# Two stacked transformer blocks: the expert tables streamed whole and multiplied densely, instead of gathered row by row

## The chip, the cores and the metric

The kernel runs on one core of a Trainium2 chip. The metric is the time of one execution on the device, in microseconds (us). All data are 32-bit floats. Engines: PE (TensorE), DVE (VectorE), ACT (ScalarE), POOL (GpSimd) and SP, which only issues DMAs here.

## The reference

256 tokens (plus 16 meta tokens in the first block) of width D = 1024 pass through two blocks. The first block is a mixer (windowed attention beside a complex diagonal state space model), a projection, and then a layer of experts:

```
q = hc @ w_query                            # 8 heads x 256
s1, s2 = scores of q against 128 + 128 keys # per head
v1, i1 = top_k(s1, 16);  v2, i2 = top_k(s2, 16)
sc, ci = top_k(v1[:, None] + v2[None, :], 16)
idx = i1[ci // 16] * 128 + i2[ci % 16]      # 16 of 16384 experts
g = softmax(sc)
act = gelu(peer_u[idx] . hc) * g
out = sum over heads and k of act * peer_v[idx]
```

So each token takes 8 x 16 = 128 of the 16384 experts. `peer_u` and `peer_v` are 16384 x 1024 each, 67.1 MB each. The second block is an even layer (dilated and differential attention) and an odd layer (block and compressed attention), each with an input projection of about 4000 columns and an output projection of 1024.

## The kernel before

Tokens are two tiles of 128 (T = 0, 1). Engines run their own programs in the order in which the code issues them; the code is written as generators whose steps are issued in turns (`steps`, `side_by_side`, `beside`, `paced`), and semaphores join the engines. Dense weights pass through a ring of 3 slots of 2 MB (`Weights`, L87): SP loads chunk i as soon as the last product that uses chunk i - 3 is done.

The order is: mixer of tile 0, with much of tile 1's projections beside it; `close_mixer(0)` (L1058), which finishes the residual, transposes it with PE and scales it by the norm's gain; `query(0)` (L1136); then `Peer` (L1247). For each of the 256 pairs (tile, head, k) POOL issues an indirect DMA that fetches, for 128 tokens, the row of u and of v (8 KB a token, `gathers`, L1487). DVE multiplies the u half with the tokens and sums (L1426), ACT applies gelu and the share and makes a diagonal matrix (L1464 to L1471), and PE adds diagonal times v half into PSUM as four products of 64 x 64 (L1486). DVE also chooses the experts of later heads between rows (`choose`, L1382). The number of slots for rows in SBUF decides how far the gathers run ahead.

While the rows come, `rest` issues attention, mixer, `close_mixer` and `query` of tile 1, and from n = 140 of 256 on `ahead` issues the whole second block of tile 0 ("lane 0") at 2.35 of its steps a row. After the last row tile 1 ("lane 1") passes through the second block alone. A lane's input projection (`project`, L1793, products at L1825) issues one product a step and is woven with the attention `stream` (L1996); lane 0 has a second bank for it (`spare`), and lane 1 inherits one of lane 0's banks. The output projection is at L1696, L1732 and, for lane 0, L1825.

## Time and profile before

| | us |
|---|---|
| median of 3 runs | 1171.27 |
| lowest, highest | 1170.03, 1173.71 |
| the profiled execution, from its first to its last instruction | 1174.8 |
| PE busy | 955.4 |
| DVE busy | 733.2 |
| ACT busy | 535.4 |
| POOL busy | 297.2 |
| mean DMA rate | 337 GB/s, 395.36 MB in all |

The profile is of one execution. Its time is its span; the page gives no time around it. Busy time is the time in which an engine had an instruction in it, and matmuls overlap in the record, so their mean duration is longer than their distance from start to start; a rate is best read from a run of them in the timeline. Line numbers are those of the kernel before.

### The profile page before, as it was taken

What the parts mean: (1) busy time and instruction counts of PE and PEld (TensorE: products, weight loads), DVE (VectorE), ACT (ScalarE), POOL (GpSimd) and SP (SyncE); (2) the same over time, 40 slices, a digit from 0 to 9 for tenths busy, and PEclk for the clock granted to TensorE, in tenths of its full rate; (3) what the DMA queues carried; (4) which work ended last, traced back from release to release, by engine and by line L of the source; (5) the groups of instructions that cost most, each with busy time, mean ns of one, the idle gap of its engine ahead of it and who ended that gap; (6) DMA issues with size and microseconds to landing.
All of it is one profiled execution on the core that took longest, in us unless ns stands there. A gap on an engine that the chain in (4) does not pass through costs nothing.

```text
span 1174.8 us, 14173 instructions
## 1 busy us (share of the span) xinstructions
PE 955.4 (81%) x4746; PEld 422.0 (36%) x4746; DVE 733.2 (62%) x2006; ACT 535.4 (46%) x1409; POOL 297.2 (25%) x298
## 2 busy tenths in 40 slices
PE   4998987866767578775798977898877799999998
PEld 4765532212222222221133332223333234554564
DVE  5876665689998575557745656656667742342353
ACT  5332259733424534434564654464674732322231
POOL 0000222353444343333332223333223610000000
PEclk9898997787877888887798988999897799999998
DMA  8044898899999999999999997999998987637630
GB/s 316 12 177 153 351 391 306 324 399 388 407 380 370 426 421 425 423 422 421 415 418 425 426 424 295 424 423 419 425 424 334 421 318 299 223 144 298 233 144 19
DMA packets 51881, 395.36 MB, mean 337 GB/s; under 512 B 5808, under 2 KB 10544, under 8 KB 11616
## 3 DMA queue, kind: packets, MB, share of 16 engines
q0 software_dynamic: 37536, 270.91, 56.8%
q1 hardware_dynamic: 13696, 122.83, 26.1%
q8 instruction: 38, 0.62, 0.2%
q10 hardware_dynamic: 576, 0.72, 0.2%
q14 instruction: 35, 0.29, 0.1%
HBM read 393.38 MB, written 1.05 MB: 336 GB/s over the span
## 4 chain that ended last, share of the span: by engine, by line
PE 47%; DVE 20%; DMA 16%; ACT 12%; issue 4%; POOL 1%; SPq 0%; DVEq 0%; ACTq 0%
PE bank L1825 16%; DMA expert_rows<-in_peer_uv,peer_idx 15%; PE bank L1486 9%; DVE expert_rows L1426 7%; PE bank L1155 4%; ACT L1555 3%; PE bank L2098 2%; ACT L1464 2%; PE bank L2057 2%; DMA x_res<-in_x 2%; PE bank L708 1%; DVE r L970 1%; PE bank L1696 1%; PE bank L1732 1%; PE bank L412 1%
## 5 line engine op out<-in xcount | busy, mean ns | idle before, releaser
L1486 PE MATMUL bank<-expert_rows,peer_diag 64*64 64x512 f32 x2048 | 328.5, 731 | 132.1 <-ACT peer_diag L1471 126.3
L1501 POOL DMA_INDIRECT expert_rows<-in_peer_uv,peer_idx x256 | 284.0, 1109 | 553.7 <-PE bank L1486 504.2
L1426 DVE CUSTOM_DVE_ANT_0 expert_rows<-expert_rows,HN 128x1024 f32<-128x1024 f32 x256 | 309.4, 1221 | 103.9 <-DMA expert_rows<-in_peer_uv,peer_idx 100.9
L1825 PE MATMUL bank<-w_ring,b_xt 128*128 128x512 f32 (+1 forms) x576 | 278.4, 610 | 3.4 <-DVE b_xt L1626 3.4
L1464 ACT ACTIVATE peer_dots<-peer_dots 128x1 f32<-128x1 f32 x256 | 51.5, 201 | 329.9 <-DVE peer_dots L1426 328.7
L1486 PEld LDWEIGHTS bank<-expert_rows,peer_diag 64*64 64x64 f32 x2048 | 63.2, 150 | 311.1 <-ACT peer_diag L1471 235.3
L1825 PEld LDWEIGHTS bank<-w_ring,b_xt 128*128 128x128 f32 x576 | 101.7, 195 | 137.9 <-issue 131.2
L1471 ACT ACTIVATE peer_diag<-peer_eyes,peer_dots 128x64 f32<-128x64 f32 x256 | 89.0, 348 | 8.8 <-PE bank L1486 0.5
L1555 ACT ACT_TABLE_LOAD x58 | 74.4, 1283 | 20.9 <-DMA cols<-in_cols 5.5
L1465 ACT ACTIVATE peer_dots<-peer_dots,peer_ex 128x1 f32<-128x1 f32 x256 | 75.4, 295 | 8.3
L1464 ACT ACT_TABLE_LOAD x51 | 65.4, 1283 | 1.9 <-DVE peer_dots L1426 0.9
L1155 PE MATMUL bank<-w_ring,xt 128*128 128x512 f32 (+1 forms) x160 | 61.5, 531 | 0.0
L1909 DVE TENSOR_REDUCE b_hs<-b_sq 128x8 f32<-128x512 f32 (+1 forms) x16 | 10.4, 653 | 69.7 <-ACT b_sq L1856 69.7
L2182 ACT ACTIVATE b_s<-b_s,b_mn 128x128 f32<-128x128 f32 (+3 forms) x96 | 39.1, 419 | 26.8 <-DVE b_mn L2123 26.6
L2123 DVE CUSTOM_DVE_ANT_0 b_s<-bank,alibi 128x128 f32<-128x128 f32 (+1 forms) x80 | 24.4, 353 | 29.5 <-PE bank L2057 25.6
L1155 PEld LDWEIGHTS bank<-w_ring,xt 128*128 128x128 f32 x160 | 29.9, 196 | 35.1 <-issue 33.7
L2604 POOL DMA_DIRECT2D out<-x_res x4 | 2.3, 564 | 136.4 <-DVE x_res L1752 110.8
L2073 PE MATMUL bank<-ident,b_s 128*128 128x128 f32 (+2 forms) x124 | 22.0, 301 | 11.9 <-DVE b_pT L2138 11.2
L2138 DVE COPY b_pT<-bank 128x512 f32<-128x512 f32 (+2 forms) x28 | 17.6, 630 | 20.3 <-PE bank L2073 13.0
L1850 ACT ACTIVATE b_raw<-bank,b_ss 128x512 f32<-128x512 f32 (+1 forms) x16 | 10.5, 654 | 38.2 <-PE bank L1825 38.2
L2073 PEld LDWEIGHTS bank<-ident,b_s 128*128 128x128 f32 (+2 forms) x124 | 16.2, 152 | 32.0 <-issue 14.7
L1022 POOL COPY last<-r 128x2 f32<-128x2 f32 x16 | 3.0, 187 | 88.9 <-DVE r L970 88.9
(408 smaller groups left out, 1159.2 us busy)
## 6 DMA issues: line engine op xcount, KB each, us to landing
w_ring<-in_w_in_e SPq DMA_DIRECT2D x16, 2048.0 KB
w_ring<-in_w_in_o SPq DMA_DIRECT2D x14, 2048.0 KB
w_ring<-in_w_query SPq DMA_DIRECT2D x8, 2048.0 KB
w_ring<-in_w_out SPq DMA_DIRECT2D x4, 2048.0 KB
w_ring<-in_w_out_e SPq DMA_DIRECT2D x4, 2048.0 KB
w_ring<-in_w_out_o SPq DMA_DIRECT2D x4, 2048.0 KB
w_ring<-in_w_in SPq DMA_DIRECT2D x2, 2048.0 KB
expert_rows<-in_peer_uv,peer_idx POOLq DMA_INDIRECT x256, 16.7
```

The lines of the kernel that those rows point to most:

```text
L1155: ins = t.pe.matmul(t.PS[4 + u % 2][:, 0:n * P], t.xt[:, k, :], t.w.at(f + i, k, c * P, (c + n) * P), start=k == 0, stop=k == KT - 1)
L1426: t.dve.tensor_tensor_reduce(u, u, t.HN[:, it // PH, :], 1.0, 0.0, ALU.mult, ALU.add, self.dots[:, it, k:k + 1]).then_inc(*self.dotted.add())
L1464: t.ach.step(t.act.activation(one, one, ACT.Gelu))
L1465: t.act.activation(one, one, ACT.Copy, scale=share).then_inc(*self.weighed.add())
L1471: t.act.activation(self.diag[:, d % self.RD, :], self.eyes[:, :], ACT.Copy, scale=one).then_inc(*self.diagd.add())
L1486: ins = t.pe.matmul(t.PS[2 * T + r][HALF * c:HALF * (c + 1), :], self.diag[tokens, d % self.RD, :], self.slot(n)[tokens, D + c * 512:D + ( ...
L1501: t.pool.indirect_dma_start(self.slot(n), None, t.dram["peer_uv"], bass.IndirectOffsetOnAxis(ap=self.idx[:, it, k:k + 1], axis=0)).then_in ...
L1555: t.act.preload_act_table_set("natural_log_exp_and_others")
L1825: ins = t.pe.matmul(pa[:, 0:n], L.xt[:, k, :], t.w.at(i, k, 0, n), start=k == 0, stop=k == KT - 1)
L2073: ins = t.pe.transpose(L.pt[0:x.m, n * P:(n + 1) * P], L.s[:, nb[id(x)] % R, n * P:n * P + x.m], t.ident[:, :])
L2123: ins = t.dve.tensor_tensor_reduce(scores(x, j), bank[id(x)][:, j * x.w:(j + 1) * x.w], bias, 1.0, 3e38, ALU.add, ALU.min, L.mn[:, column( ...
L2182: ins = t.act.activation(p, p, ACT.Exp, bias=L.mn[:, column(x, j)], scale=-1.0, **kw)
```

## The change

`Peer` goes and `Experts` comes. `peer_u` and `peer_v` are laid out in 32 chunks of 2 MB each and go once through the weight ring. `activations` computes u . h for all 16384 experts and all 256 tokens: 128 tiles of 128 experts, each 8 products (contraction 128) that stream 256 tokens; ACT's gelu writes the results to G, 128 KB a partition. Beside it go `query(1)` and the choice of experts of both tiles, which no longer forms an index but leaves both key numbers and the share. The scores and keys lie in the room of G's last tiles, so the gelu of pairs 50 and 54 waits for the choice of 8 and of 16 heads. `weights` makes, token by token, a 128 x 128 table of shares: DVE makes a 128 x 128 table of (first key number = column) times share, POOL one of (second key number = column), PE multiplies the two, and DVE multiplies G by the result, four tokens at a time. `values` then multiplies G with all of `peer_v`: 128 tiles x 2 token tiles x 2 halves, each a product that streams 512 columns. Mixer and closing of tile 1 run before this with nothing beside them but `query(0)` next to attention, and `close_mixer` folds the norm's factor into its transposes by a product with a diagonal matrix. The second block of both tiles starts after `values`, lane 1 60 steps behind lane 0, one step of each in turn, each with one bank for its projection. `woven` (L2208) looks at a step's needs after issuing and not before; the joins on POOL become steps.

The diff, cut to its core:

```diff
-EVEN_PACE, ODD_PACE, AHEAD = (1.0, 0.8), (0.7, 0.45), 2.35
+EVEN_PACE, ODD_PACE, LAG = (1.0, 0.8), (0.7, 0.45), 60
+PEER_TILES, TILES_A_CHUNK = 128, 4
+QUERY_BEHIND = (1, 3, 5, 7)
...
-LOADS = [("w_in", 768, 512), ("w_in", 512, 256), ("w_in", 0, 512)] + QT * TILE
+NCHUNK = PEER_TILES // TILES_A_CHUNK
+LOADS = [("w_in", 768, 512), ("w_in", 512, 256), ("w_in", 0, 512)]
+LOADS += [("glu_w", 0, 512), ("w_out", 0, 512), ("w_out", 512, 512)]
+LOADS += [("w_query", c, CHUNK) for c in range(0, 2048, CHUNK)]
+LOADS += [("glu_w", 0, 512), ("w_out", 0, 512), ("w_out", 512, 512)]
+for _c in range(NCHUNK):
+    LOADS += [("peer_u", _c, CHUNK)]
+    if _c in QUERY_BEHIND:
+        LOADS += [("w_query", QUERY_BEHIND.index(_c) * CHUNK, CHUNK)]
+LOADS += [("peer_v", c, CHUNK) for c in range(NCHUNK)]
...
@@ attention1, pe
-            t.pe.wait_ge(*t.scores_ready[0])
+            t.pe.wait_ge(*t.x_turned[0])
@@ close_mixer, pe and act
+        yield
+        t.pe.wait_ge(*rooted.at(5))
         for h in range(2):
-            t.pe.wait_ge(*added.at(h + 1))
             for k in range(4):
-                ins = t.pe.transpose(t.PS[6 + h][:, k * P:(k + 1) * P],
-                                     t.X[:, T, (4 * h + k) * P:(4 * h + k + 1) * P], t.ident[:, :])
+                ins = t.pe.matmul(t.PS[6 + h][:, k * P:(k + 1) * P], t.X[:, T, (4 * h + k) * P:(4 * h + k + 1) * P],
+                                  t.rdiag[:, :], start=True, stop=True)
             ins.then_inc(*turned.add())
             yield
+        t.ach.step(t.act.activation(t.rstd[:, 5:6], t.root[:, 5:6], ACT.Exp, scale=-0.5))
+        t.act.activation(t.rdiag[:, :], t.ident[:, :], ACT.Copy, scale=t.rstd[:, 5:6]).then_inc(*rooted.add())
@@ query
-    units = [(0, 0, 2), (0, 2, 2)] + [(i, 0, 4) for i in range(1, PH // 2)]
+    units = [(i, 0, 4) for i in range(PH // 2)]
     NQ = len(units)
+        t.pe.wait_ge(*(t.x_turned[1] if T else t.heads_ready[1]))
+        t.pe.wait_ge(*t.x_turned[T])
@@ class Peer goes, class Experts comes
+    def share(self, T):
...
+        def act():
+            t.act.wait_ge(*self.shared.at(2 * T + 1))
+            logs(t)
+            t.act.activation(sc, sc, ACT.Exp).then_inc(*self.expd.add())
...
+    def turn(self, T, bank):
...
+            t.pe.wait_ge(*self.chosen.at((T + 1) * PH))
+            t.pe.wait_ge(*self.shared.at(2 * T + 2))
+            for n, a in enumerate(lists):
+                ins = t.pe.transpose(bank[:, n * P:(n + 1) * P], a.rearrange("p h k -> p (h k)"), t.ident[:, :])
...
+    def activations(self, banks):
+        of = [load_of("peer_u", 0, c) for c in range(NCHUNK)]
+        pairs = TILES_A_CHUNK // 2
+        def pe():
+            t.pe.wait_ge(*t.x_turned[1])
+            for c in range(NCHUNK):
+                t.w.wait(t.pe, of[c])
+                for n in range(c * pairs, (c + 1) * pairs):
+                    if n >= 2:
+                        t.pe.wait_ge(*self.kept.at(n - 1))
+                    for x in range(2):
+                        m = (2 * (n % pairs) + x) * P
+                        for k in range(KT):
+                            ins = t.pe.matmul(banks[n % 2][:, x * SEQ:(x + 1) * SEQ], t.w.at(of[c], k, m, m + P),
+                                              t.hT[:, k, :], start=k == 0, stop=k == KT - 1)
+                    ins.then_inc(*self.seen.add())
+                    if n % pairs == pairs - 1:
+                        t.w.free(of[c], *self.seen.at(n + 1))
+                    yield
+        def act():
+            t.act.wait_ge(*t.x_turned[1])
+            for n in range(PEER_TILES // 2):
+                yield
+                if 2 * n in self.overlaid:
+                    t.act.wait_ge(*self.overlaid[2 * n])
+                t.act.wait_ge(*self.seen.at(n + 1))
+                gelus(t)
+                t.act.activation(t.G[:, 2 * n:2 * n + 2, :].rearrange("p i t -> p (i t)"), banks[n % 2][:, :],
+                                 ACT.Gelu).then_inc(*self.kept.add())
+        return steps(pe(), act())
+    def weights(self, banks):
+        t, Q = self.t, self.GROUP
+        N = SEQ // Q
+        iota = t.row("iota")
+        def at(n):
+            return slice(n * Q, (n + 1) * Q)
+        def pool():
+            t.pool.wait_ge(*self.seen.at(PEER_TILES // 2))
+            for n in range(N):
+                if n % (N // QT) == 0:
+                    t.pool.wait_ge(*self.placed.at(n * Q // P + 1))
+                if n >= 2:
+                    t.pool.wait_ge(*self.spread.at(n - 1))
+                for x in range(Q):
+                    ins = t.pool.tensor_scalar(t.hot[:, n % 2, 1, x, :], iota, self.turned[:, 1, n * Q + x:n * Q + x + 1],
+                                               None, ALU.is_equal)
+                ins.then_inc(*self.second.add())
+                yield
+        def dve():
+            t.dve.wait_ge(*self.kept.at(PEER_TILES // 2))
+            t.dve.wait_ge(*self.placed.at(QT))
+            for n in range(N + 1):
+                if n < N:
+                    if n >= 2:
+                        t.dve.wait_ge(*self.spread.at(n - 1))
+                    for x in range(Q):
+                        m = n * Q + x
+                        ins = t.dve.tensor_scalar(t.hot[:, n % 2, 0, x, :], iota, self.turned[:, 0, m:m + 1],
+                                                  self.turned[:, 2, m:m + 1], ALU.is_equal, ALU.mult)
+                    ins.then_inc(*self.first.add())
+                if n:
+                    t.dve.wait_ge(*self.spread.at(n))
+                    g = t.G[:, :, at(n - 1)]
+                    t.dve.tensor_tensor(g, banks[(n - 1) % 2][:, :].rearrange("p (t i) -> p i t", t=Q), g,
+                                        ALU.mult).then_inc(*self.weighed.add())
+                yield
+        def pe():
+            for n in range(N):
+                t.pe.wait_ge(*self.first.at(n + 1))
+                t.pe.wait_ge(*self.second.at(n + 1))
+                if n >= 2:
+                    t.pe.wait_ge(*self.weighed.at(n - 1))
+                for x in range(Q):
+                    ins = t.pe.matmul(banks[n % 2][:, x * NKEY:(x + 1) * NKEY], t.hot[:, n % 2, 0, x, :],
+                                      t.hot[:, n % 2, 1, x, :], start=True, stop=True)
+                ins.then_inc(*self.spread.add())
+                yield
+        return steps(pool(), dve(), pe())
+    def values(self, banks):
+        t, N = self.t, NCHUNK
+        of = [load_of("peer_v", 0, c) for c in range(N)]
+        t.pe.wait_ge(*self.weighed.at(SEQ // self.GROUP))
+        for c in range(N):
+            t.w.wait(t.pe, of[c])
+            order = [(x, T) for x in range(TILES_A_CHUNK) for T in range(QT)]
+            if c == N - 1:
+                order.sort(key=lambda a: a[1])
+            for x, T in order:
+                i = c * TILES_A_CHUNK + x
+                for h in range(2):
+                    ins = t.pe.matmul(banks[2 * T + h][:, :], t.G[:, i, T * P:(T + 1) * P],
+                                      t.w.at(of[c], 2 * x + h, 0, 512), start=i == 0, stop=i == PEER_TILES - 1)
+                    if c == N - 1 and x == TILES_A_CHUNK - 1:
+                        ins.then_inc(*self.summed.add())
+                if x % 2 and T and c < N - 1:
+                    if x == TILES_A_CHUNK - 1:
+                        ins.then_inc(*self.summed.add())
+                        t.w.free(of[c], *self.summed.at(c + 1))
+                    yield
+        t.w.free(of[N - 1], *self.summed.at(N - 1 + 2 * QT))
+        for T in range(QT):
+            for h in range(2):
+                x = t.X[:, T, h * 512:(h + 1) * 512]
+                t.dve.wait_ge(*self.summed.at(N + 2 * T + h))
+                t.dve.tensor_tensor(x, banks[2 * T + h][:, :], x, ALU.add).then_inc(*self.total.add())
@@ class Lane
-        self.each, self.lag, self.lead = 512 // w, 2, (3, 0)[T]
+        self.each, self.lag, self.lead = 512 // w, 2, 0
@@ both_blocks
-    asked, started = query(t, 0), peer.begin()
-    for _ in range(7):
...
+    run(side_by_side(query(t, 0), attention1(t, 1)))
-    rest = paced((lambda: asked, 2.0), (lambda: attention1(t, 1), 1.0), (lambda: mix_attention(t, 1), 1.0), (lambda: ssm(t, 1), 1.1),
-                 (lambda: close_mixer(t, 1), 1.0), (lambda: query(t, 1), 0.7))
+    run(mix_attention(t, 1))
+    for _ in ssm(t, 1):
+        t.w.pump(t.sp)
+    run(close_mixer(t, 1))
+    t.w.pump(t.sp)
+    free = PEER_TILES - 28672 // (SEQ * 4)
+    peer.overlaid = {free: peer.chosen.at(PH), free + 8: peer.chosen.at(QT * PH)}
+    asked, chosen = query(t, 1), one_by_one(lambda: peer.choose(0), lambda: peer.share(0), lambda: peer.choose(1),
+                                            lambda: peer.share(1))
+    for n, _ in enumerate(peer.activations((t.PS[0], t.PS[1]))):
+        t.w.pump(t.sp)
+        if n > 2:
+            next(asked, None)
+        next(chosen, None)
+    run(asked)
+    run(chosen)
+    for T in range(QT):
+        run(peer.turn(T, t.PS[2 + T]))
+    run(peer.weights((t.PS[2], t.PS[3])))
...
-    lanes = [Lane(t, T, room, [t.PS[i] for i in banks], spare)
-             for T, room, banks, spare in ((0, near, (0, 1, 5, 4), t.PS[6]), (1, far, (2, 3, 6, 7), None))]
+    lanes = [Lane(t, T, room, [t.PS[i] for i in banks]) for T, banks in ((0, (0, 1, 5, 4)), (1, (2, 3, 6, 7)))]
+    for n, _ in enumerate(peer.values([t.PS[4 + i] for i in range(4)])):
+        t.w.pump(t.sp)
...
-    for n, _ in enumerate(steps(peer.vector(), peer.scalar(), peer.tensor())):
-        next(rest, None)
...
-    run(ahead)
...
-    run(main)
+    one = second_block(lanes[0], (lambda: lambdas(t, ev), lambda: even_layer(lanes[0], ev, EVEN_PACE[0]),
+                                  lambda: odd_layer(lanes[0], od, ODD_PACE[0])), out)
+    two = second_block(lanes[1], (lambda: even_layer(lanes[1], ev, EVEN_PACE[1]),
+                                  lambda: beside(odd_layer(lanes[1], od, ODD_PACE[1]),
+                                                 positions(t, od, peer.total.at(4), lanes[0]), 1.0)), out)
+    for _ in itertools.islice(one, LAG):
+        pass
+    run(side_by_side(one, two))
```

## Rows read from the trace of the kernel before

**Rows 1.** Windows by stage: stretch, engines' busy us, granted clock, DMA share, GB/s.

```profile
0.00:116.00 116.00, 93.98 (x575) 66.80 (x575) 80.04 (x229) 45.15 (x98) 6.85 (x30) 0.94 0.42 162
116.00:965.00 849.00, 664.17 (x3369) 247.12 (x3367) 576.66 (x1554) 430.88 (x1144) 284.62 (x257) 0.86 0.97 395
965.00:1175.00 210.00, 197.24 (x804) 108.04 (x804) 76.47 (x225) 59.38 (x169) 5.71 (x11) 0.98 0.51 196
```

**Rows 2.** Costliest groups: busy us, mean ns | idle before and its releasers.

```profile
L1486 PE MATMUL bank<-expert_rows,peer_diag 64*64 64x512 f32 x2048 | 328.5, 731 | 132.1 <-ACT peer_diag L1471 126.3 <-issue 4.6
L1426 DVE CUSTOM_DVE_ANT_0 expert_rows<-expert_rows,HN 128x1024 f32<-128x1024 f32 x256 | 309.4, 1221 | 103.9 <-DMA expert_rows<-in_peer_uv,peer_idx 100.9 <-issue 1.8
L1825 PE MATMUL bank<-w_ring,b_xt 128*128 128x512 f32 x544 | 268.8, 621 | 3.4 <-DVE b_xt L1626 3.4
```

**Rows 3.** Windows of 25 us, one amid the gathers, one in the last stage.

```profile
400.00:425.00 25.00, 14.15 (x76) 3.55 (x68) 15.52 (x36) 12.47 (x31) 6.94 (x7) 0.73 1.01 424
975.00:1000.00 25.00, 25.00 (x71) 11.57 (x70) 6.51 (x18) 7.15 (x15) 0.00 (x0) 1.00 0.71 263
```

**Rows 4.** Timeline of PE: start us, us, instructions in one run.

```profile
50.06 7.41 PE L359 MATMUL bank<-x_t,w_ring 128*128 128x128 f32 x64
116.21 3.69 PE L1155 MATMUL bank<-w_ring,xt 128*128 128x256 f32 x16
133.74 7.03 PE L1155 MATMUL bank<-w_ring,xt 128*128 128x512 f32 x16
1164.34 7.13 PE L1732 MATMUL bank<-w_ring,b_xt 128*128 128x512 f32 x16 [0.30 <-DVE b_xt L1742]
```

**Rows 5.** Timelines of ACT and DVE around `close_mixer` of tile 0.

```profile
117.01 0.20 ACT L1107 ACTIVATE rstd<-root 128x1 f32<-128x1 f32 x1
100.11 0.46 DVE L985 TENSOR_TENSOR g<-r,sin 128x256 f32<-128x256 f32 x1
105.48 0.87 DVE L1009 TENSOR_SCALAR mT<-zs,cols 128x128 f32<-128x128 f32 x4
116.22 0.69 DVE L1123 TENSOR_TENSOR xt<-bank,cols 128x512 f32<-128x512 f32 x1 [0.15 <-PE bank L1083]
```

**Rows 6.** PE in attention and mixing of tile 1: two groups, then the timeline.

```profile
L590 PE MATMUL bank<-kv,apt 128*128 128x64 f32 x32 | 8.5, 416 | 0.0
L571 PE MATMUL bank<-KTt,QT 64*128 64x272 f32 x16 | 3.5, 515 | 3.7 <-DVE amn L641 3.7
230.75 3.70 PE L708 MATMUL bank<-w_ring,mT 128*128 128x512 f32 x8
```

**Rows 7.** Timeline of DVE: one scan and the next, in tile 0.

```profile
75.30 0.79 DVE L970 TENSOR_TENSOR_SCAN r<-small,v 128x144 f32<-128x144 f32 x2
78.07 0.79 DVE L970 TENSOR_TENSOR_SCAN r<-small,v 128x144 f32<-128x144 f32 x2
```

**Rows 8.** Timeline of DVE: first step of one head's choice, and the step after it.

```profile
126.95 0.29 DVE L1307 MAX8 peer_v<-S 128x8 f32<-128x128 f32 x1
136.39 0.18 DVE L1345 SCALAR_TENSOR_TENSOR peer_ef<-peer_e 128x16 f32<-128x16 f32 x1
```

**Rows 9.** Element-wise work of DVE and POOL by form.

```profile
L653 DVE TENSOR_TENSOR attn<-bank,arden 128x512 f32<-128x512 f32 x2 | 1.4, 690 | 5.5 <-PE bank L604 5.5
L1930 DVE TENSOR_SCALAR b_sq<-b_sq 128x512 f32<-128x512 f32 x4 | 1.7, 426 | 7.6 <-ACT b_gate L1866 7.6
L1586 POOL COPY e_K<-e_K 128x512 f32<-128x512 f32 x2 | 1.2, 608 | 0.5 <-POOL e_K L1586 0.4
L1586 POOL COPY e_K<-o_KS 128x256 f32<-128x256 f32 x1 | 0.4, 400 | 0.1
```

**Rows 10.** Lane 0's dense products (577 to 965 us); two forms of ACT.

```profile
L1825 PE MATMUL bank<-w_ring,b_xt 128*128 128x512 f32 x304 | 156.0, 632 | 1.4 <-DVE b_xt L1626 1.4
L1850 ACT ACTIVATE b_raw<-bank,b_ss 128x512 f32<-128x512 f32 x14 | 9.5, 681 | 33.5 <-PE bank L1825 33.5
L1464 ACT ACT_TABLE_LOAD x51 | 65.4, 1283 | 1.9 <-DVE peer_dots L1426 0.9
```

550 lines of the change are left out of this document (175 added, 375 removed).

## The prediction

> **What bounds the kernel now.** I read the windows by stage first. Between 116 and 965 us, 849 of the 1175 us, the DMA engines are busy 0.97 of the time at 395 GB/s and PE for 664 us; before and after it PE has 94 of 116 and 197 of 210 us [rows 1]. Then the groups: DVE's product of a gathered row and the tokens idled 104 us, 101 of them for the gather, and PE's product with the v half idled 132 us for ACT's diagonal, the next link of the same chain [rows 2]. So the gathers bound the middle, and they hide all the rest that lies there: mixer and query of tile 1, choice of the experts, and lane 0's second block. The last 210 us are bound by PE. What counts for the change is not that DMA is full, but what PE costs once it makes all products.
>
> **The price of a product.** This is where one can be wrong by a factor of two. A product of 32-bit floats leaves two MATMUL records; a transpose leaves one. `query(0)` makes 8 products for its first unit of two heads and the timeline has 16 records; a unit of four heads, again 8 products, has 16; the last projection, 8 products behind its wait, has 16 [rows 4]. The runs give the distance from record to record, with one record's own 0.38 or 0.59 us taken off the run: 256 columns (3.69 - 0.38) / 15 = 0.221 us; 512 columns (7.03 - 0.59) / 15 = 0.429 and (7.13 - 0.59) / 15 = 0.436; 128 columns 7.41 / 64 = 0.116, and 0.11 without the tail of the run [rows 4]. So a product costs 0.44 us with 256 columns, 0.86 with 512, 0.22 with 128. The weight loads lie beneath: even at 128 columns, with a load for each record, the distance is 0.11. These are prices at the upper of PE's two clock levels (2.4 GHz), which a stretch with PE busy all the time holds (granted 1.00, PE 25.00 of 25 us); amid the gathers, with PE at 14.15 of 25 us, 0.73 was granted [rows 3].
>
> **What goes.** 256 gathers, 2048 PE records (328.5 us), DVE's 309.4 us, ACT's small steps and their table loads [rows 2, 10]. With them goes the cover: what lay beside them must now be paid wherever PE is the bound.
>
> **The sum, stage by stage, on the profiled span of 1174.8 us.**
>
> 1. Up to the turned tokens of tile 0. The head of the program stays; DVE's last placing ends at 116.9 [rows 5]. New: the transposes wait for the norm's factor, ready at 117.2, then ACT's diagonal (0.3, estimate from ACT steps as small as the 0.20 there), 8 products with 128 columns (1.8), and one placing of 0.7: 120.
> 2. `query(0)` beside attention of tile 1. PE in order: 32 products x 0.86 = 27.5; 16 transposes x 0.11 = 1.8; 16 score products x 0.22 = 3.5; attention 16 records with 272 columns x 0.23 = 3.7, 32 with 64 x 0.11 = 3.5, 16 transposes and the meta product 2.6 [rows 4, 6]: 42.6. One bank for the projection and ACT's copies cost waits; 5 us is my value between 0 (the other lane fills all) and 12 (eight small rounds at 1.5). 168.
> 3. Mixing of attention: transposes 0.7, placing 0.7, two runs of 3.7 [rows 6], adds: 9.5. 177.
> 4. State space model of tile 1, bound by DVE: its steps follow each other by 78.07 - 75.30 = 2.77 us [rows 7]; 16 x 2.77 = 44.3, and from the last turning back to the end of the scaling 106.35 - 100.57 = 5.8 [rows 5]. 227. Closing, from 106.35 to the 120 of stage 1: 13.6. **241** is when the dense stage starts.
> 5. `activations`. 128 x 8 = 1024 products with 256 columns = 2048 records x 0.221 = 452. Beside it in PE's order `query(1)`: 27.5 + 1.8 + 3.5 = 33. 64 waits for a free bank at some 0.05: 3. Sum 488. Hidden: a chunk takes PE 64 x 0.221 = 14.1 us and the DMA 2.1 MB at 424 GB/s [rows 3] = 4.9 us, so the ring of 3 never runs dry, even with the four query chunks. Hidden too, if barely by its order: the choice takes DVE 136.39 - 126.95 = 9.4 us a head [rows 8], 75 for a tile. Tile 0's ends at 316; then `share(0)` waits, because its exponential stands on ACT behind the gelu of pair 32, at 241 + 33 x 7.1 + 33 = 508; tile 1's ends at 585, and gelu 54, which waits for it, is due at 241 + 33 + 55 x 7.1 = 664. If that cover were gone, each us of it would stall PE. **729**.
> 6. Last exponential, sums, transposes, copy, in a row: gelu 0.7, table load 1.3 [rows 10], the rest an estimate of 2.5: **734**.
> 7. `weights`, 64 groups of four tokens. DVE: four steps with 128 elements, 0.19 apart as 0.87 us for four with a tail of 0.3 says [rows 5], and one product of 512 elements, 0.69, its issue 0.6 [rows 9]: 1.36. POOL: no such step in the trace; its copies take 0.40 with 256 elements and 0.61 with 512 [rows 9], so 0.30 with 128, and a scalar operand may cost more: 1.2 to 1.6 for four. PE: 8 records, 0.9 us at the upper level and 1.75 at the lower; PE would be busy about half the time, as in the window with 0.73 granted [rows 3], so I reckon with some of it at the lower. The engines pass groups on with two buffers, so the slowest sets the pace and not their sum. 1.3 a group (83 us) is the lower bound, 2.6 (166) the upper, all three in a row twice slowed; I take 1.8, nearest to PE at the lower level: 115. **849**.
> 8. `values`: 512 products with 512 columns = 1024 records x 0.43 = 440; DMA again 4.9 us a chunk beneath 13.8; adding up 2. **1291**.
> 9. Second block of both lanes. Lane 1: PE was busy 197 us of 210 [rows 1]. Lane 0: 304 records x 0.43 and 16 short ones x 0.25 [rows 10] = 135, and its smaller attention, from the counts of its other groups at 0.11, 33: 168. Together 365. That is a floor on one in-order PE. Idle: lane 1 alone had 10 to 13. New: one bank a lane, so that each chunk's first product waits for ACT's two copies (2 x 0.68 [rows 10]) less the other lane's product (0.86): 32 x 0.5 = 16. The ring: chunk i is loaded once chunk i - 3, the other lane's last but one, is done; two chunks in flight leave it 7 to 14 us for the 4.9 of transfer and some 2 of latency, so some wait. I take 40 in all, between 10 (filled by each other) and 115 (a transfer in the open for one in two of 36 chunks, and the banks). 405. **1696**. To the end of the span 1174.8 - 1171.5 = 3.3 [rows 4]: **1699**.
>
> The span of the profiled execution is 3.5 us above the median of the runs; I take that off: **1695 us**, 45% slower.
>
> **A rule weighed.** SBUF-to-SBUF `tensor_scalar` on DVE ran 512 elements in 0.43 us where a product of tensors took 0.69 [rows 9], so it streams faster than an element a cycle. The Trainium skill (SBUF — State Buffer, "Who interferes with whom") says that such two-port steps and GpSimd steps lock each other out of a shared port pair for the whole instruction. No row here has both at once, so no run here shows it yet. By that rule four DVE steps and four POOL steps of a group would follow one another.
>
> **The rivals.**
>
> - *DVE and POOL exclude each other in `weights`.* From the rows: 4 x 0.19 + 4 x 0.30 to 0.40 = 2.0 to 2.4 us a group, 128 to 150 instead of 115; end at 1710 to 1730. For it: DVE's short `tensor_scalar`; against it: nothing seen yet. The rule named above gives this. 0.2.
> - *The lanes starve the ring.* If chunk ends of both lanes fall together, the next load is in the open for both: 36 chunks x 2 to 3 us = 75 to 110 more: 1785. For it: a ring of 3 for two consumers; against it: LAG and attention steps stagger them. 0.2.
> - *Everything overlaps well*: weights at 1.4 (90), second block 380: 1645. 0.12.
> - *Not slower.* The tables are bound by their transfers and not by PE: 2 x 158 us (67.1 MB at 424 GB/s) in place of 892, 1695 - 576 = 1119. It would take a record of 256 columns in 4.9 / 64 = 0.077 us or less; 0.221 was measured in every warm run. To break even with 1171, the 892 would have to shrink to 368, below 0.091. 0.01.
>
> **How the numbers follow.** The forecast case has 0.47; the rivals as given. All but the last are slower by hundreds of us: PE's sum alone, 94 + 892 + 33 + 365, is 1384. So slower 0.98, and 0.01 each for faster and for the same (0.3% is about what the runs can tell). Range: the bounds give 1699 less 10 (stages 1 to 4), 12 (0.216 a record), 32 and 30 at the low end = 1615, and 15, 15, 51 and 75 more at the high end = 1855. Not all fall together; 8 in 10 I give to 1625 to 1805.
>
> **What the profile after would show.** Right: 2048 records with 256 columns about 0.22 apart and 1024 with 512 columns about 0.43 apart, granted clock 1.00, DMA share about 0.35 in both; `activations` from about 241 to 729; no wait for `w_ring` in it; 64 groups 1.8 apart with PE busy half the time. The step of the sum that falls is then the stage whose length differs. What makes the whole wrong: records closer than 0.1 us, a dense stage in which DMA is full, or a stall of PE at pair 54.

## The result, and the profile after

The changed kernel takes 1763.24 us (median of 4 runs, 1762.21 to 1769.84), the kernel before 1172.26 beside it: a ratio of 1.5065, 95% interval 1.5031 to 1.5098. The forecast was 1695 us with a range of 1625 to 1805. The profiled execution took 1769.84 us, 6.6 above the median, and its span is 1768.4 us; all stages below are from that span. Ratios leave out three executions that count as slow: one of `before_bare` (2967.89 us), one of `high_all` (1112.09) and one of the kernel before beside `high`, `high_all` and `three_noact` (1224.75).

The page after, first its busy times, then the costliest groups (columns as in [rows 2]):

```profile
PE 1619.2 (92%) x6244; PEld 1040.0 (59%) x6244; DVE 533.5 (30%) x1717; ACT 239.1 (14%) x581; POOL 163.1 (9%) x298
...
L1377 PE MATMUL bank<-hT,w_ring 128*128 128x256 f32 x2048 | 446.9, 380 | 0.8 <-DVE hT L1136 0.8
L1465 PE MATMUL bank<-w_ring,G 128*128 128x512 f32 x1024 | 442.0, 595 | 0.8 <-DVE G L1434 0.8
...
L1414 POOL TENSOR_SCALAR hot<-rows,peer_turned 128x128 f32<-128x128 f32 x256 | 150.0, 604 | 632.8 <-DVE peer_turned L1355 632.8
```

PE is busy 0.92 of the span. Two lines hold half of the time: the 1024 products of `activations` in 2048 records, the 512 of `values` in 1024. Neither waited: 0.8 us of idle time in each group. So the count of two records a product, on which the forecast stood, holds. The line of POOL is the third reading: 256 steps of 0.604 us.

By stage, in the columns of [rows 1]; the first two answer to its first row, the rest has no counterpart but its last:

```profile
0.00:121.00 121.00, 95.72 (x580) 68.64 (x581) 80.18 (x229) 46.71 (x102) 6.86 (x30) 0.93 0.44 166
168.00:254.00 86.00, 59.17 (x329) 39.78 (x328) 50.08 (x144) 12.12 (x28) 0.00 (x0) 0.70 0.26 94
254.00:731.00 477.00, 476.66 (x2160) 407.44 (x2160) 137.42 (x549) 47.74 (x79) 0.00 (x0) 1.00 0.43 155
735.00:888.00 153.00, 108.44 (x514) 94.52 (x513) 116.40 (x321) 0.00 (x0) 149.99 (x256) 0.69 0.02 9
888.00:1330.00 442.00, 442.00 (x1027) 195.71 (x1028) 2.11 (x4) 0.00 (x0) 0.00 (x0) 0.99 0.42 152
1330.00:1765.00 435.00, 393.90 (x1488) 211.69 (x1486) 138.89 (x439) 119.92 (x337) 5.71 (x11) 0.96 0.50 191
```

Read it from the right: in both dense stages the clock is at the upper level, PE fills them, and DMA is at 0.43 and 0.42. In `weights` (735 to 888) DMA is idle, and the engine that fills the stretch is POOL: 149.99 of 153 us. In the second block PE is busy for 394 of 435 us. Before, the gathers kept DMA at 0.97 for 849 us [rows 1]. The traffic fell from 395 to 261 MB and the time rose.

Where the 594 us of difference between the spans come from can be laid out by what replaced what. Before, 116 us of head, 849 of gathers with everything beside them, 210 of lane 1. After: 254 until the dense stage starts (138 more, for tile 1's mixer and closing now stand in the open), 477 + 4 + 153 + 442 = 1076 for the experts in place of 849, 438 for two lanes in place of 210. 138 + 227 + 228 = 593.

### The profile page after: what moved, and what is told of

Same layout as the page of the kernel before. It is cut to its first block, busy times and chain, and to the rows that moved or that the text cites. A ratio compares the mean times of both kernels' runs of the same rounds, so it can differ in the third digit from the quotient of the medians.

```text
span 1768.4 us, 15867 instructions
## 1 busy us (share of the span) xinstructions
PE 1619.2 (92%) x6244; PEld 1040.0 (59%) x6244; DVE 533.5 (30%) x1717; ACT 239.1 (14%) x581; POOL 163.1 (9%) x298
## 3 DMA queue, kind: packets, MB, share of 16 engines
q0 software_dynamic: 608, 1.99, 0.3%
HBM read 258.70 MB, written 1.05 MB: 147 GB/s over the span
## 4 chain that ended last, share of the span: by engine, by line
PE 79%; DVE 4%; issue 3%; ACT 2%; DMA 1%; POOL 0%; DVEq 0%; ACTq 0%; POOLq 0%
PE bank L1465 25%; PE bank L1377 25%; PE bank L1796 14%; PE bank L1445 5%; PE bank L1167 2%; PE bank L2028 2%; PE bank L2069 1%; DVE hot L1428 1%; PE bank L2044 1%; PE bank L934 1%; PE bank L1667 1%; DVE G L1434 1%; ACT b_raw L1821 1%; PE bank L2224 1%; PE bank L1082 1%
## 5 line engine op out<-in xcount | busy, mean ns | idle before, releaser
L1377 PE MATMUL bank<-hT,w_ring 128*128 128x256 f32 x2048 | 446.9, 380 | 0.8 <-DVE hT L1136 0.8
L1465 PE MATMUL bank<-w_ring,G 128*128 128x512 f32 x1024 | 442.0, 595 | 0.8 <-DVE G L1434 0.8
L1377 PEld LDWEIGHTS bank<-hT,w_ring 128*128 128x128 f32 x2048 | 389.9, 191 | 57.4 <-issue 3.8
L1465 PEld LDWEIGHTS bank<-w_ring,G 128*128 128x128 f32 x1024 | 195.4, 191 | 246.8 <-issue 245.8
L1796 PE MATMUL bank<-w_ring,b_xt 128*128 128x512 f32 (+1 forms) x608 | 281.3, 594 | 25.4 <-ACT b_sq L1827 16.3
L1414 POOL TENSOR_SCALAR hot<-rows,peer_turned 128x128 f32<-128x128 f32 x256 | 150.0, 604 | 632.8 <-DVE peer_turned L1355 632.8
L1445 PE MATMUL bank<-hot 128*128 128x128 f32 x512 | 108.4, 379 | 43.8 <-issue 33.0
L1445 PEld LDWEIGHTS bank<-hot 128*128 128x128 f32 x512 | 94.5, 277 | 57.6 <-issue 37.7
L1428 DVE TENSOR_SCALAR hot<-rows,peer_turned 128x128 f32<-128x128 f32 x256 | 77.5, 364 | 0.1
L1167 PE MATMUL bank<-w_ring,hT 128*128 128x512 f32 x128 | 60.7, 618 | 4.8 <-ACT qs L1207 3.6
L1434 DVE TENSOR_TENSOR G<-bank,G 128x512 f32<-128x512 f32 x64 | 44.2, 690 | 36.3 <-PE bank L1445 36.1
L1167 PEld LDWEIGHTS bank<-w_ring,hT 128*128 128x128 f32 x128 | 24.5, 197 | 32.3 <-issue 31.2
L2094 DVE CUSTOM_DVE_ANT_0 b_s<-bank,alibi 128x128 f32<-128x128 f32 (+1 forms) x80 | 24.5, 353 | 52.4 <-PE bank L2028 45.9
```

Source lines behind the costliest of these rows:

```text
L1167: ins = t.pe.matmul(asks[u % NB][:, 0:n * P], t.hT[:, k, T * P:(T + 1) * P], t.w.at(f[i], k, c * P, (c + n) * P), start=k == 0, stop=k == ...
L1377: ins = t.pe.matmul(banks[n % 2][:, x * SEQ:(x + 1) * SEQ], t.w.at(of[c], k, m, m + P), t.hT[:, k, :], start=k == 0, stop=k == KT - 1)
L1414: ins = t.pool.tensor_scalar(t.hot[:, n % 2, 1, x, :], iota, self.turned[:, 1, n * Q + x:n * Q + x + 1], None, ALU.is_equal)
L1428: ins = t.dve.tensor_scalar(t.hot[:, n % 2, 0, x, :], iota, self.turned[:, 0, m:m + 1], self.turned[:, 2, m:m + 1], ALU.is_equal, ALU.mult)
L1434: t.dve.tensor_tensor(g, banks[(n - 1) % 2][:, :].rearrange("p (t i) -> p i t", t=Q), g, ALU.mult).then_inc(*self.weighed.add())
L1445: ins = t.pe.matmul(banks[n % 2][:, x * NKEY:(x + 1) * NKEY], t.hot[:, n % 2, 0, x, :], t.hot[:, n % 2, 1, x, :], start=True, stop=True)
```

## The experiments

Each is a run beside the kernel before on the same chip; a ratio is against that kernel. Stage lengths are from the profile of each.

### A quarter of the products, all of the transfers

```diff
-                        for k in range(KT):
+                        for k in range(KT // 4):
...
-                for h in range(2):
+                for h in range(2 if x == 3 else 0):
```

> Left out: three of four products in `activations` (k = 2 to 7) and in `values` (three of four expert tiles); all transfers stay. Theory A (PE's price of a product sets both dense stages, the transfers lie 5 us a chunk beneath): activations fall from 478 to 160 to 215 (32 x 4.9 = 157 of transfers for the table and 4 more chunks for the query; then the choice on DVE, 150 us and a wait, comes up), values from 442 to 155 to 175; the whole to 1165 to 1235, so that even products at a quarter of the price would not make this kernel clearly faster than the one before. Theory B (the chunks' transfers, 8.2 us from issue to landing, are what the stages wait for): values would stay over 32 x 8.2 = 262 and the whole over 1300.

1232.76 us in one run. Two windows of the trace, `activations` and `values`:

```profile
251.00:479.00 228.00, 159.03 (x626) 116.56 (x627) 138.22 (x552) 47.53 (x79) 0.00 (x0) 0.90 0.77 318
636.00:797.00 161.00, 121.36 (x262) 48.28 (x263) 2.52 (x4) 0.00 (x0) 0.00 (x0) 0.97 0.97 407
```

`values` went to 161 us with DMA at 0.97: 5.0 us a chunk, so the 8.2 us from issue to landing are shared by chunks in flight, and theory B is out. `activations` took 228, 13 more than I allowed, with DMA at 0.77. Four of the waits there:

```profile
PEld bank L1377 <- DMA w_ring<-in_peer_u: 34.9, 21, 2.6
...
ACT G L1392 <- DVE peer_e L1298: 24.5, 1, 24.5
...
PE bank L1377 <- ACT G L1392: 21.4, 2, 21.0
PE bank L1167 <- DMA w_ring<-in_w_query: 21.0, 3, 7.8
```

The rows read: who waited, for whom, us in total, times, longest. The choice that was free beneath 477 us now holds ACT's gelu for 24.5 us in one piece, and PE behind it for 21. That is the stall at pair 54 that the prediction put 79 us away: it exists, and appears once PE is fast enough. The whole is inside theory A's range. So PE's price of a product made both dense stages and 530 us of the time; and with it gone this order is still 5% slower than the kernel before.

### The products on the upper 16 bits

```diff
+def high(ap):
+    return ap.bitcast(mybir.dt.bfloat16)[:, 1::2]
...
-    t.pe.matmul(banks[n % 2][...], t.w.at(of[c], k, m, m + P), t.hT[:, k, :], ...)
+    t.pe.matmul(banks[n % 2][...], high(t.w.at(of[c], k, m, m + P)), high(t.hT[:, k, :]), ...)
```

(and the same at `values`)

> The products of `activations` and `values` read only the upper 16 bits of each 32-bit number of both operands (as bfloat16, every second element of the same tiles, so the lower bits are cut off); transfers and all other work stay. Theory A (the two records and their price come with 32-bit operands): one record a product at 0.107 us for 256 columns and 0.213 for 512, and both stages go where the kernel with a quarter of the products had them, 228 and 160 us by the choice and the transfers; whole 1225 to 1245. Theory B (a record's price goes by its columns alone, or the stride costs double): a product costs half of before, 0.213 and 0.43; activations 228 to 260, values 220 to 230, whole 1290 to 1340. Against the kernel before it is slower either way.

1236.50 us (1234.97 to 1237.11), ratio 1.0546, interval 1.0526 to 1.0565. The two groups by line (shortest, median, longest ns; first and last start) and one run in the timeline:

```profile
L1381 PE MATMUL bank<-hT,w_ring x1024: 273/275/417, 248.7 to 479.8; 128*128 128x256 bf16 x171
L1469 PE MATMUL bank<-w_ring,G x512: 386/387/628, 637.0 to 798.4; 128*128 128x512 bf16 x171
306.52 1.98 PE L1381 MATMUL bank<-hT,w_ring 128*128 128x256 bf16 x16
```

1024 records for 1024 products: the second record is gone, and the distance within a run is (1.98 - 0.28) / 15 = 0.11 us against 0.22. So a product costs a quarter, as theory A had it. The stages take 231 and 162 us, and the time lands inside A's range and 4 us from the kernel that left three quarters of the products out. So the price that carried the forecast comes with the 32-bit operands.

### The same in the second block's projections

```diff
-                ins = t.pe.matmul(pa[:, 0:n], L.xt[:, k, :], t.w.at(i, k, 0, n), ...)
+                ins = t.pe.matmul(pa[:, 0:n], high(L.xt[:, k, :]), high(t.w.at(i, k, 0, n)), ...)
```

(and the edits of `pool3` and `warm` below)

> As `high`, and the second block's projections on the upper 16 bits too, POOL with three of the four rows in `weights`, and the six extra records a step in the state space model of tile 1. `weights` 131 and not 153, the start of the dense stage 5 us earlier. Second block, PE: 281 us of the projections become 70, so 183 busy of 392. Theory A (PE is its only bound): it goes to the transfers, 36 chunks x 5 = 180, and the chains on DVE and ACT, 250 to 330 us and not 438; whole 1020 to 1110: faster than the kernel before. Theory B (the chains between the engines hold a lane up nearly as long as its PE work): 380 or more; whole 1150 or more.

1098.24 us (1093.52 to 1112.09), ratio 0.935, interval 0.9309 to 0.939. The second block's window:

```profile
779.00:1095.00 316.00, 236.50 (x1174) 147.64 (x1171) 135.10 (x432) 116.89 (x330) 6.25 (x12) 0.81 0.66 263
```

316 us against 434, inside theory A's range. PE is busy 236 us and not 183, and the granted clock is 0.81 here and was 0.96. For the projections the trace shows the clock's part: their records are busy for 106 us and not 70, and of the 197 distances from one to the very next, 107 are 0.22 to 0.24 us and 58 are 0.40 to 0.43, the price at the lower level. The other 17 us have no cause shown. This kernel is faster than the one before, but it gives away the lower half of every number in these products, so it measures their price and is no version to use. With 32-bit products none here is faster.

### Is POOL's step its own price?

`pool_alone` takes DVE's work away beside POOL:

```diff
-                    for x in range(Q):
+                    for x in range(Q if n < 2 else 1):
                         m = n * Q + x
                         ins = t.dve.tensor_scalar(t.hot[:, n % 2, 0, x, :], ...)
```

> Left out: from the third group of `weights` on, DVE makes one of its four one-hot rows a group and not four (its other three rows are stale). Theory A (POOL's step costs its own 0.597 us, whatever DVE does): POOL's 256 steps stay at 0.59 to 0.60 us, the group at 2.39 us, the stage at 153 us, the whole within 3 us of 1763. Theory B (DVE's tensor_scalar and POOL's shut each other out, and POOL's 0.597 is 0.30 of work and 0.30 of waiting): POOL's step falls to 0.30 to 0.45 us, the group to 1.4 to 1.8, the stage to 90 to 115, the whole to 1700 to 1725.

1759.61 us in one run. POOL's group in the changed kernel and in this one:

```profile
L1414 POOL TENSOR_SCALAR hot<-rows,peer_turned x256: 591/597/689, 735.0 to 884.4; 128x128 f32<-128x128 f32 x128
```

```profile
L1414 POOL TENSOR_SCALAR hot<-rows,peer_turned x256: 592/597/677, 732.5 to 881.3; 128x128 f32<-128x128 f32 x128
```

0.597 us in the median both times. The steps start 0.58 us apart, four of them make a group of 2.34 us (not the 2.39 of my expectation), and 64 groups 150 of the 153 us. The whole came out 0.4 us below the range of theory A, in one run. Theory B, the exclusion of the two engines, falls for this pair of steps. The trace of the changed kernel says the same step by step: 138 of POOL's steps start while DVE runs one of its own and take 0.597 us in the median, the other 118 take 0.596. Their busy times said it already: 150.0 and 77.5 us of `tensor_scalar` in a stage of 153 can't have stood one behind another.

### POOL makes three of four rows

```diff
-                for x in range(Q):
+                for x in range(1, Q):
                     ins = t.pool.tensor_scalar(t.hot[:, n % 2, 1, x, :], ...)
...
+                    t.dve.tensor_scalar(t.hot[:, n % 2, 1, 0, :], iota, self.turned[:, 1, n * Q:n * Q + 1],
+                                        None, ALU.is_equal)
```

> POOL makes three of the four rows of a group, DVE five. Theory A (the pace of `weights` is POOL's four steps in a row, 4 x 0.597 = 2.39): the pace passes to DVE, 5 x 0.295 + 0.60 = 2.08 and some tenths of a us of waits, 2.1 to 2.2; stage 135 to 141, 12 to 18 us less, whole 1745 to 1751. Theory C (PE at the lower of its clock levels sets the pace with its waits): the group stays at 2.39, the stage at 153, the whole at 1763.

1739.3 us in one run. Its window of `weights`:

```profile
733.00:864.00 131.00, 89.97 (x514) 77.28 (x512) 127.11 (x385) 0.00 (x0) 113.36 (x192) 0.84 0.03 11
```

131 us, 2.0 a group; DVE now fills the stage (127 of 131). So the pace passed to DVE, as in theory A, but the stage is 4 us better than A's best and the whole 6 us. DVE is busy 1.99 us a group; A had put its steps 0.295 us apart and added some tenths of waits that didn't come. The steps follow each other by 0.27 us in the median behind the comparison with one scalar and by 0.28 on average behind one with two. In the group shown the first distance is 0.21:

```profile
800.51 0.28 DVE L1426 TENSOR_SCALAR hot<-rows,peer_turned 128x128 f32<-128x128 f32 x1
800.72 1.16 DVE L1430 TENSOR_SCALAR hot<-rows,peer_turned 128x128 f32<-128x128 f32 x4
```

Theory C is out.

### Three engines

```diff
+                    t.dve.tensor_tensor(t.hot[:, n % 2, 0, :, :], bm(iota, Q), bc(self.turned[:, 0, at(n)], NKEY), ALU.is_equal)
+                    t.dve.tensor_tensor(t.hot[:, n % 2, 1, 0:Q // 2, :], bm(iota, Q // 2), bc(...), ALU.is_equal)
...
+                    ins = t.act.activation(t.hot[:, n % 2, 0, x, :], t.hot[:, n % 2, 0, x, :], ACT.Copy, scale=...)
...
-                for x in range(Q):
+                for x in range(Q // 2, Q):
                     ins = t.pool.tensor_scalar(t.hot[:, n % 2, 1, x, :], ...)
```

> The rows of a group over three engines: DVE compares four tokens in one step of 512 elements and two more in one of 256, ACT multiplies by the share, POOL makes two rows. By groups: DVE 0.60 + 0.33 + 0.60 = 1.53, POOL 1.19, ACT 4 x 0.2 to 0.3 = 1.0, PE eight records 0.9 at the upper clock level and 1.78 at the lower. If POOL was what bound the stage, it falls from 153 to 100 to 128 us (1.6 to 2.0 a group, the upper end if PE stays at the lower level), the whole to 1710 to 1738. If a wait between the engines bound it, it stays over 140.

1749.84 us (1744.41 to 1752.48), ratio 1.4939, interval 1.4894 to 1.4983: faster than the changed kernel, slower than `pool3`. `weights` took 139 us, between the two cases I had given:

```profile
731.00:870.00 139.00, 98.05 (x512) 85.56 (x512) 104.11 (x193) 81.68 (x256) 120.01 (x128) 0.77 0.02 8
```

POOL is busy for 120 us with half of its steps. One group in the timeline shows its two, with DVE's wide comparisons beside them:

```profile
800.94 1.88 POOL L1415 TENSOR_SCALAR hot<-rows,peer_turned 128x128 f32<-128x128 f32 x2 [0.79 <-PE bank L1456]
801.41 0.68 DVE L1427 TENSOR_TENSOR hot<-rows,peer_turned 128x512 f32<-128x512 f32 x1
802.01 0.42 DVE L1429 TENSOR_TENSOR hot<-rows,peer_turned 128x256 f32<-128x256 f32 x1
802.13 1.28 ACT L1443 ACTIVATE hot<-hot,peer_turned 128x128 f32<-128x128 f32 x4 [1.40 <-DVE hot L1427]
```

0.94 us a step on average, where POOL alone or beside DVE's `tensor_scalar` took 0.597. DVE or ACT? `three_noact` leaves three of ACT's four steps out (`for x in range(1)` in ACT's loop):

> As the version over three engines, where POOL's row took 0.83 to 0.94 us and not 0.597. Left out: ACT multiplies one of a group's four rows by its share and not four. Theory D (DVE's comparisons with two inputs in SBUF slow POOL): POOL's row stays over 0.8 us and the group over 1.7. Theory E (ACT's four steps in SBUF slow it): POOL's row falls to 0.60 to 0.65 us and the group to 1.6 or less.

1726.04 us in one run:

```profile
L1415 POOL TENSOR_SCALAR hot<-rows,peer_turned x128: 592/832/1373, 731.5 to 843.3; 128x128 f32<-128x128 f32 x128
730.00:850.00 120.00, 80.53 (x523) 68.51 (x524) 106.05 (x197) 25.73 (x65) 110.56 (x128) 0.94 0.04 16
```

ACT's busy time fell from 82 to 26 us and POOL's long steps stayed, so theory E is out. The median of 0.832 misleads: no step took that long. It is the mean of 0.617 and 1.047, the two steps at the middle of two separate halves. The two steps of one group:

```profile
770.29 0.69 DVE L1435 TENSOR_TENSOR G<-bank,G 128x512 f32<-128x512 f32 x1
770.53 0.60 POOL L1415 TENSOR_SCALAR hot<-rows,peer_turned 128x128 f32<-128x128 f32 x1
...
770.90 0.68 DVE L1427 TENSOR_TENSOR hot<-rows,peer_turned 128x512 f32<-128x512 f32 x1
...
771.11 1.20 POOL L1415 TENSOR_SCALAR hot<-rows,peer_turned 128x128 f32<-128x128 f32 x1
771.50 0.42 DVE L1429 TENSOR_TENSOR hot<-rows,peer_turned 128x256 f32<-128x256 f32 x1
```

The first starts beside DVE's product of G, which has one input in PSUM, and takes 0.60 us. The second starts while a comparison with two inputs in SBUF runs, and takes twice that. It is so for all: in each of `three_engines` and `three_noact` 64 steps start while such a comparison runs and take 1.05 to 1.375 us, and the 64 others take 0.59 to 0.62. Each of the 128 long ones ends 0.384 to 0.388 us after DVE's second comparison (L1429) has ended, so it waits for DVE and isn't spread out beside it. DVE's own comparison keeps its 0.68 us in the median. So theory D. POOL's 110.56 us are 1.73 of the 1.76 us of a group. What ACT cost was in the main a link of the chain, 1.28 us between DVE's comparison and PE; POOL's time rose by 9 us with it.

### Where the dense stage starts

```diff
         drive(0)
         for j in range(ST + 2):
+            if T == 1:
+                keep_warm(t, 3)
```

> Six extra records of 272 columns a step of the state space model of tile 1 on PE (they write a bank that nobody reads). Theory A (the model's steps take 3.03 us and not the 2.77 of before, since PE runs at its lower level there and every second step waits 0.52 us for its drive): PE stays at the upper level, the steps take 2.77 to 2.85, the stage falls by 3 to 6 us and the closing by 1 to 2; whole 1756 to 1760. Theory B (the wait is one of order and not of the clock): the added 1.4 us a step keep PE busier, nothing is gained or some us are lost; whole 1763 to 1770.

1761.36 us (1759.26 to 1763.57), ratio 1.5043, interval 1.5018 to 1.5068: not to be told from the changed kernel's 1.5065 by the time alone. The stretch can be. From 168 to 246 us PE's granted clock is 0.96; in the changed kernel it is 0.69:

```profile
168.00:246.00 78.00, 66.45 (x410) 47.51 (x410) 48.85 (x143) 10.25 (x24) 0.00 (x0) 0.96 0.24 86
```

```profile
168.00:246.00 78.00, 54.97 (x311) 36.71 (x310) 47.53 (x138) 10.08 (x23) 0.00 (x0) 0.69 0.18 63
```

DVE's scans follow each other by 2.73 us (200.16, 202.89, 205.63) and not by 2.73 and 3.34 in turn (218.89, 221.62, 224.96 in the changed kernel). From the end of tile 0's last placing to the start of the dense stage the three kernels with this edit (`warm`, `best`, `high_all`) take 125.1 to 125.6 us, the nine without it 128.3 to 130.8, the changed kernel itself being the 130.8. Against the eight others without it that is 2.7 to 4.3 us. So theory A holds in kind, though its 1756 to 1760 for the whole was missed by 1.4, and the clock costs some 4 us there. The changed kernel's own profile has one loss more, which lies further ahead: its first eight records of tile 0's query ran mostly at the lower level (granted 0.59 from 118 to 130 us), the same eight at the upper in all other traces of kernels with `Experts`. PE there, in the changed kernel and then in `lag0`:

```profile
118.25 3.79 PE L1096 MATMUL bank<-rdiag,x_res 128*128 128x128 f32 x16 [3.02 <-ACT rdiag L1121]
122.86 6.17 PE L1167 MATMUL bank<-w_ring,hT 128*128 128x512 f32 x8 [0.83 <-issue]
```

```profile
118.66 2.05 PE L1096 MATMUL bank<-rdiag,x_res 128*128 128x128 f32 x16 [3.02 <-ACT rdiag L1121]
121.54 3.67 PE L1167 MATMUL bank<-w_ring,hT 128*128 128x512 f32 x8 [0.83 <-issue]
```

### One lane after the other

```diff
-    for _ in itertools.islice(one, LAG):
-        pass
-    run(side_by_side(one, two))
+    run(one)
+    run(two)
```

> The two lanes of the second block one after the other, nothing else changed. Theory A (PE is the floor: 394 of 438 us busy, and side by side saves only the idle time of a lane alone, 10 to 20 us each): the second block takes 2 x 197 to 2 x 215, 395 to 430 us with its end, so the whole is 1730 to 1763: the same or up to 30 us faster, for one lane alone has the ring to itself. Theory B (side by side covers much waiting of each lane): each lane alone takes 240 or more, the whole is 1800 or more.

1782.20 us (1781.59 to 1785.05), ratio 1.5229, interval 1.5204 to 1.5255. Neither theory for the whole: the second block took 456 us, 18 more than side by side. The two lanes in it, first lane 0, then lane 1:

```profile
1324.00:1574.00 250.00, 197.64 (x693) 105.25 (x691) 65.14 (x219) 63.17 (x175) 1.10 (x2) 0.90 0.47 175
1574.00:1780.20 206.20, 194.56 (x796) 106.65 (x796) 75.48 (x223) 56.73 (x162) 5.16 (x11) 0.98 0.50 192
```

Lane 1 alone fits theory A (206 us), lane 0 alone fits theory B (250). They differ in the banks: lane 0 has one for its projection, and lane 1, which starts once lane 0 is finished, takes over a second one from it. No run separates this from what else differs between the lanes, but all 8 waits for the one bank (10.9 us) are lane 0's; the longest single wait is its output projection's for the attention's last result, 7.0 us. PE is busy 392 us of the 456, as in the changed kernel (394), so side by side saves a third of the idle time (64 to 44 us) and nothing else.

### Both lanes from the same step

```diff
-EVEN_PACE, ODD_PACE, LAG = (1.0, 0.8), (0.7, 0.45), 60
+EVEN_PACE, ODD_PACE, LAG = (1.0, 0.8), (0.7, 0.45), 0
```

> The second lane of the second block starts with the first and not 60 steps behind. Theory A (the ring of three is enough for two lanes, since a chunk keeps PE 6.9 us and its transfer takes 5): waits of PE for w_ring stay under 12 us, second block 425 to 450. Theory B (my rival of the starved ring: chunk ends of both lanes fall together): waits for w_ring of 40 us or more, second block over 470.

1794.83 us in one run. PE's waits in the second block, first of the changed kernel, then of this one:

```profile
PE bank L1796 <- ACT b_sq L1827: 16.3, 15, 1.7
PE bank L1796 <- DMA w_ring<-in_w_out_e: 2.3, 1, 2.3
PE bank L1796 <- DMA w_ring<-in_w_in_o: 1.6, 1, 1.6
```

```profile
PE bank L1796 <- DMA w_ring<-in_w_in_e: 23.2, 6, 7.3
PE bank L1796 <- DMA w_ring<-in_w_in_o: 14.2, 5, 7.4
PE bank L1796 <- ACT b_sq L1827: 2.5, 4, 0.7
```

The second block grew from 438 to some 471 us and the waits for the ring from 3.9 to 37.4. This sits at theory B's edge (40 and 470), not at A's. The 33 us of both are not one for one: the wait for ACT's copies fell by 14 us, and PE was busy 11 us longer, at a lower granted clock (0.82 and 0.83 in the first and the last stretch). The starved ring is a real mechanism of this code, and the lag of 60 steps is what keeps it away.

### What the gathers' cover was worth

The kernel before, with lane 0's second block behind the gathers:

```diff
-EVEN_PACE, ODD_PACE, AHEAD = (1.0, 0.8), (0.7, 0.45), 2.35
+EVEN_PACE, ODD_PACE, AHEAD = (1.0, 0.8), (0.7, 0.45), 0.0
```

> The kernel before, with lane 0's second block not amid the gathers but after them, ahead of lane 1's. Theory A (its cover is what the change gives up as well: PE needs the same time for lane 0 as for lane 1): the whole rises by 185 to 215 us, to 1355 to 1385, while the gathers stay bound by DMA, 845 us. Theory B (lane 0 also slowed the gathers): it rises by under 160.

1301.58 us (three runs from 1298.08 to 1302.19, and the one left out), ratio 1.1099, interval 1.1077 to 1.1121: some 130 us more and not 185 to 215. Theory B. PE's product with the v half, in the kernel before and in this one:

```profile
L1486 PE MATMUL bank<-expert_rows,peer_diag x2048: 589/640/1113, 147.1 to 960.8; 64*64 64x512 f32 x187
```

```profile
L1486 PE MATMUL bank<-expert_rows,peer_diag x2048: 588/792/1114, 147.6 to 855.9; 64*64 64x512 f32 x187
```

The last gathered row is used 105 us earlier. The queue of the weights (packets, MB, share) from 116 us to the end of the gathers, in the kernel before and in this one:

```profile
q1 hardware_dynamic: 7153, 66.12, 18.7%
```

```profile
q1 hardware_dynamic: 3536, 27.47, 8.8%
```

The 38.6 MB that went are lane 0's weights: 91 us at the 424 GB/s of [rows 3], 98 at the mean 395 of [rows 1], of the 105 us. So gathers bound by DMA hide PE's work here, but the weights put beside them are paid for by their bytes; what the last 7 to 14 us are isn't shown. Lane 0 by itself, behind the gathers:

```profile
872.00:1090.00 218.00, 184.67 (x655) 102.64 (x654) 60.74 (x208) 61.36 (x168) 0.60 (x1) 0.88 0.48 183
```

### The two exact gains together

`pool3` and `warm` in one kernel.

> The two gains of the exact versions together: POOL with three of the four rows of a group in `weights`, and six extra records a step of tile 1's state space model. Theory A (the stages stand one behind another on PE and their gains add): 131 us for `weights` and not 153, the dense stage starts 5 us earlier; whole 1731 to 1739, still half as long again as the kernel before. Theory B (a gain in one stage is given back in a later one): 1745 or more.

1737.77 us (1733.28 to 1739.45), ratio 1.4819, interval 1.4778 to 1.486, inside theory A's range. `weights` takes 132 us, the dense stage starts at 248.1, and `values` and the second block keep their 442 and 434 us. By stage nothing is given back. By the time alone only `pool3`'s gain is clear: its single run, 1739.3, lies in the range of this kernel. Together they gain 25 us on the changed kernel, and 565 to the kernel before stay.

## Why the prediction was right, step by step

The direction, the mechanism and the size held: 1763 against 1695 in a range up to 1805. The profiled span is 69 us over the 1699 of the sum. The centre was low by 68 us, and two terms carry it, `weights` and the second block, each for a reason that the sum didn't have; the bounds of the range held them. The stages, in us of the span:

| step | forecast length | measured | over |
|---|---|---|---|
| 1 to 4, until the dense stage | 241 | 253.6 | +12.6 |
| 5, `activations` | 488 | 478 | -10 |
| 6, last share and turn | 5 | 4 | -1 |
| 7, `weights` | 115 | 153 | +38 |
| 8, `values` | 442 | 442 | 0 |
| 9, second block | 405 | 435 | +30 |

- **The price of a product** was right, and it carried the forecast. `activations` came out 10 us short since in a long run a record of 256 columns is 0.216 us behind the other and not 0.221; with 512 columns, (10.46 - 0.59) / 23 = 0.429, as forecast:

```profile
399.72 4.70 PE L1377 MATMUL bank<-hT,w_ring 128*128 128x256 f32 x21
999.73 10.46 PE L1465 MATMUL bank<-w_ring,G 128*128 128x512 f32 x24
```

  `high` shows that the second record, and half of each one's distance, come with the operands' width. The sign of a DMA share about 0.35 came out as 0.43 and 0.42.
- **Steps 1 to 4.** The sum priced PE at the upper level throughout, and most of the 12.6 us is the lower one. The prediction named the missing cover and did not price what PE's clock does without it. In tile 1's state space model (3.3 us) I took DVE's pace in tile 0's, 2.77 us a step, for it. There PE had other work beside it; here nothing lies beside it, the granted clock is 0.69, and every second step of DVE waits 0.52 us for PE's drive; `warm` shows that these waits go with the clock. In `close_mixer` the 16 records with the diagonal, priced at 1.8 us, take 3.79 in tile 0 and 2.97 in tile 1, against 2.05 where the clock is at its upper level. From the first of them to the end of the second placing it is 4.5 and 3.7 us, at the upper level 2.8 (`lag0`), and the sum had 2.5. Tile 0's query lost 2.5 us more to it, in this profile alone, and tile 1's first eight output records 1.7 (5.37 for 3.68).
- **Step 5's hidden parts** were hidden: 0.3 us of waits of PE for `w_ring` and none for ACT in 477 us. `quarter` and `high` show the cover's far end, where the choice holds gelu 54 for 24.5 us.
- **Step 7** is the term of the sum that was most mis-sized. It took PE at the lower clock for the pace, 1.8 us a group, and 1.2 to 1.6 for POOL's four steps, from POOL's copies (0.40 us with 256 elements [rows 9]). POOL's `tensor_scalar` with 128 takes 0.597 us, and four make 2.34 us a group. PE did run at the lower level (granted 0.69) and was busy for 108 of the 153 us, but it waited: with three of POOL's steps in place of four the group fell to 2.0. The copy was the wrong neighbour for the operation. The bound of 166 us held the stage, though it had been worked out for another case (all three engines in a row).
- **The rival of the excluded port** reached the right length, 2.0 to 2.4 us a group, by a mechanism that `pool_alone` refutes. Its length alone would have passed for proof. The Trainium skill (SBUF — State Buffer, "Who interferes with whom") lists `tensor_scalar` among the DVE steps that can enter a two-port mode and then contend with GpSimd. Here POOL's step took 0.597 us with and without it; whether DVE's 128 elements ran in such a mode no run shows. The same section of the Trainium skill says that a DVE instruction with two inputs in SBUF contends with a GpSimd instruction that reads SBUF. With this the runs agree: 1.05 to 1.375 us for POOL's steps that start beside one in `three_noact` and `three_engines`, 0.59 to 0.62 for the others.
- **Step 9.** The idle time was right, 41 us against 40, and the wait for one bank as a sum: 16.3 us against 16, but in 15 waits of 1.1 and not 32 of 0.5, so by luck. What was left of the 40 for the ring, some 12, was 3.9. PE's own time failed: 394 and not 365. For lane 0 I multiplied 304 records by 0.43, and its small ones by 0.11, the distances within unbroken runs. But busy time also holds the tail of each run, and woven with attention the runs are short: the same line is busy 281.3 us for 608 records here, 0.46 each, in some 100 runs, and the transposes 20.5 us for 124. Lane 0 by itself shows it: PE is busy for 184.7 us with two banks (`before_bare`), for 197.6 with one (`seq`), where I had 168. Those 17 and 13 us make up the 29; how much of them is the lower clock (0.88 and 0.90 granted) isn't shown. That twice lane 1's 197 us [rows 1] is 394 as well is chance: lane 0 has fewer records.
- **The starved ring** did not happen at the lag of 60; `lag0` shows it, 33 us more of waits for the ring and not the 75 to 110 I gave it.
- **Everything overlaps well** and **not slower** did not happen. `quarter` gives the latter its number: 1233 us with the products at DMA's pace, where I had reckoned 1119. 34 us of that are the choice that comes up and the transfers of the query (`activations` 228 against 158 + 36), the others the misses of steps 1 to 4, 7 and 9, which are the same there (10, 38 and 26).
